# A ring of four raw weight buffers for the late products of a decoder layer, and new slots for those products

### What is the reference?

```python
proj = x @ w_in[l]
da_q, da_k, da_v, rw_cols, gate_cols = _split_cols(proj, IN_SPLITS)
...
y_da = o.reshape(B, S, DA_V) @ w_da_proj[l]              # attention's projection
...
y = _rwkv7_recurrence(r_h, heads(decay), k_h, v_h, -kk, kk * a_h)
...
y_rw = (y * g_out) @ w_rw_proj[l]

gate_a, gate_b = _split_cols(gate_cols, (D, D))
mixed = jax.nn.sigmoid(gate_a) * y_da + jax.nn.sigmoid(gate_b) * y_rw
x = _layer_norm(DN_ALPHA * x + mixed @ w_mix_out[l], ln1_g[l], ln1_b[l])

m = _layer_norm(mem, mem_ln_g[l], mem_ln_b[l])           # memory rows of the cross-attention
```

### What does the change do?

The raw tiles of the late products go through four buffers instead of two: the two raw ones, and two that lie in tensors that the features no longer need (`values_prev` and the first 1024 columns of `running_decay`). ScalarE issues the load of tile t + 5 (before t + 3) in tile t's slot. The slots of the products are no longer one behind the other: gate_a, gate_b and da are spread over the iterations 27 to 31 of the loop over groups (before: 27 to 30, each of which prepares the group after it) and over the four steps of the state behind the loop. The memory rows are turned before da instead of behind it, and their scaled form lies in the key rows of the next stage. The merge of gate_a with da goes to the last slot. The next stage's prefetch waits for gate_b alone. Cut to its core:

```diff
@@ -195,9 +195,10 @@
-    def __init__(self, nc, sem, items, raw_slots, slots):
+    def __init__(self, nc, sem, items, raw_slots, slots, wide_from=None, wide=0):
         self.nc, self.items, self.R, self.N = nc, items, raw_slots, slots
-        self.w_in = [sem(f"item_in{j}") for j in range(raw_slots)]
+        self.wide_from, self.wide = len(items) if wide_from is None else wide_from, wide
+        self.w_in = [sem(f"item_in{j}") for j in range(max(raw_slots, wide))]
         self.hi_out, self.lo_out, self.used = sem("high_ready"), sem("low_ready"), sem("item_used")
         self.order = [sum(it[2] is None for it in items[:n]) for n in range(len(items) + 1)]
@@ -220,24 +221,43 @@
         slot = self.order[n] % self.N
         return self.view(self.high, slot, shape), self.view(self.low, slot, shape)
+    def raw_slot(self, n):
+
+        w = n - self.wide_from
+        if w < 0:
+            return n % self.R, n // self.R
+        slot = w % self.wide
+        return slot, w // self.wide + (self.wide_from // self.R if slot < self.R else 0)
+
+    def raw_before(self, n):
+
+        w = n - self.wide_from
+        if w >= self.wide:
+            return n - self.wide
+        if w >= self.R:
+            return None
+        return n - self.R if n >= self.R else None
+
     def load(self, sp, n):
         src, shape, _ = self.items[n]
-        if n >= self.R:
-            sp.wait_ge(self.lo_out, n - self.R + 1)
-        sp.dma_start(self.view(self.raw, n % self.R, shape), src).then_inc(self.w_in[n % self.R], 16)
+        slot, _ = self.raw_slot(n)
+        if self.raw_before(n) is not None:
+            sp.wait_ge(self.lo_out, self.raw_before(n) + 1)
+        sp.dma_start(self.view(self.raw, slot, shape), src).then_inc(self.w_in[slot], 16)
     def hi(self, act, n):
         _, shape, targets = self.items[n]
-        act.wait_ge(self.w_in[n % self.R], 16 * (n // self.R) + 16)
+        slot, use = self.raw_slot(n)
+        act.wait_ge(self.w_in[slot], 16 * use + 16)
         if targets is None and self.order[n] >= self.N:
             act.wait_ge(self.used, self.order[n] - self.N + 1)
-        self.nc.scalar.copy(self.parts(n)[0], self.view(self.raw, n % self.R, shape)).then_inc(self.hi_out, 1)
+        self.nc.scalar.copy(self.parts(n)[0], self.view(self.raw, slot, shape)).then_inc(self.hi_out, 1)
...
@@ -693,9 +713,9 @@
             src, c0 = (tile_rows(d["w_da_proj"][0]), 0) if name == "da" else (w_in, GATE0 + D * (name == "gate_b"))
             at[name, k] = len(items)
             items.append((src[:, k:k + 1, c0:c0 + D], (1, D), None))
-        LATE_SLOT = [t + t // KT for t in range(len(LATE))]
-        AFTER_LAST = 2
-        split = Split(nc, sem, items, 2, 3)
+        LATE_SLOT = (2, 3, 5, 7, 8, 9, 12, 14) + (16, 17, 18, 20, 22, 24, 26, 27) + (36, 38, 39, 41, 42, 44, 45, 46)
+        MEM_TURN = (30, 33)
+        split = Split(nc, sem, items, 2, 3, at[LATE[0]], 4)
         split.take_raw(ctx)
         split.take_parts(ctx)
@@ -742,13 +762,14 @@
         own_read = sb("own_read", [P, 2, CHUNK])
         r_prev = sb("receptance_prev", [P, 2, OWN])
         vprev = sb("values_prev", [P, S])
+        split.raw += [vprev[:, :], run[:, :, :].rearrange("p c n -> p (c n)")[:, 0:S]]
         mem = nc.alloc_sbuf_tensor_at("mem_in_window", [P, MT_, D], F32, offset=key_at)
         attn_parts = [nc.alloc_sbuf_tensor_at("attn_" + part, [P, KT, OWN], F32R, offset=rate_at + 4 * S * j)
                       for j, part in enumerate(("high", "low"))]
-        mem_scaled_to = [x[:, :].rearrange("p (k n) -> p k n", n=MEM) for x in (rate, acc)]
+        mem_scaled_to = [late.keys[:, part, :].rearrange("p (k n) -> p k n", n=MEM) for part in range(2)]
         stats, moments, mem_rstd = sb("mem_stats", [P, 2, 6]), sb("mem_moments", [P, 2]), sb("mem_rstd", [P, MT_])
         gate_out, attn_hi, attn_lo, merged = sem("gate_out"), sem("attn_hi"), sem("attn_lo"), sem("merged")
         mem_in, mem_var, mem_rstd_out, mem_normed, mem_turned, mem_scaled, mem_hi = (
@@ -804,6 +825,11 @@
             return (n + 3) // 2 if n % 2 and (n + 3) // 2 < 2 * PAIRS else None
+        def feature_slot(ahead, slot):
+
+            i = min(ahead // G + 1, PAIRS)
+            return i, SLOTS * (ahead - G * (i - 1)) + slot
+
         GROUPS = G * PAIRS
         STATES = NC - 1
         READ, YS = 2 * P - CHUNK, P
@@ -864,8 +890,8 @@
                     elif i + 1 == PAIRS:
                         load_late(0, 1)
                     else:
-                        load_late(2, 4)
                         sp.wait_ge(feat_ready, 2 * PAIRS)
+                        load_late(2, 6)
                         sp.dma_start(mem[:, :, :], d["mem"][0].rearrange("(t p) n -> p t n", p=P)).then_inc(mem_in, 16)
                 elif i + 1 < PAIRS:
                     split.load(sp, at["V", i + 1])
@@ -878,7 +904,6 @@
                 if maps_in(n) is not None:
                     scatter(maps_in(n))
             split.wait_used(sp, at["gate_b", KT - 1])
-            split.wait_used(sp, at["da", KT - 3])
             late.prefetch(sp)
         def halves(half):
@@ -960,8 +985,9 @@
                     if name == "gate_a":
                         pe.wait_ge(feat_ready, 2 * PAIRS)
                     else:
-                        pe.wait_ge(gate_out, 1 + (name == "da"))
+                        pe.wait_ge(gate_out, 1)
                     if name == "da":
+                        pe.wait_ge(mem_scaled, 2)
                         pe.wait_ge(attn_lo, 1)
                 wh, wl = split.parts(n)
                 own = slice(OWN0, S)
@@ -976,7 +1002,7 @@
                 if part == 0:
                     pe.wait_ge(mem_normed, MT_)
-                    pe.wait_ge(merged, 1)
+                    pe.wait_ge(gate_out, 2)
                 else:
                     pe.wait_ge(mem_scaled, 1)
                 for j in range(KT // 2):
@@ -992,11 +1018,10 @@
             def fill(i, slot):
                 if i == PAIRS:
-                    slot -= AFTER_LAST
                     if slot in LATE_SLOT:
                         late_product(*LATE[LATE_SLOT.index(slot)])
-                    elif slot in (28, 31):
-                        turn_memory((slot - 28) // 3)
+                    elif slot in MEM_TURN:
+                        turn_memory(MEM_TURN.index(slot))
                     return
                 quarter, at_slot = slot // SLOTS, slot % SLOTS
                 if at_slot in UNIT_SLOTS:
@@ -1233,8 +1258,7 @@
                 back, front, ahead = n >= 0, n + 1 < GROUPS, n + 1
                 def fill_slot(slot):
-                    if front:
-                        fill(ahead // G + 1, SLOTS * (ahead % G) + slot)
+                    fill(*feature_slot(ahead, slot))
                 if back:
                     join16(n)
@@ -1309,6 +1333,7 @@
                 group(n)
             for j in range(4):
                 state_step(GROUPS - 1, j)
+                fill(*feature_slot(GROUPS + 1, j))
         @block.scalar
         def _(act):
@@ -1368,28 +1393,28 @@
             def late_step(slot):
                 t = LATE_SLOT.index(slot) if slot in LATE_SLOT else len(LATE)
-                if 4 <= t + 3 < len(LATE):
-                    split.load(act, at[LATE[t + 3]])
+                if 6 <= t + 5 < len(LATE):
+                    split.load(act, at[LATE[t + 5]])
                 if t + 2 < len(LATE):
                     split.hi(act, at[LATE[t + 2]])
-                if slot in (3, 5):
-                    t = (slot - 3) // 2
+                if slot in (5, 7):
+                    t = slot // 7
                     act.wait_ge(mem_var, t + 1)
                     chain.link(a.activation(mem_rstd[:, t:t + 1], moments[:, 1:2], ACT.Ln, bias=m.eps[:, 0:1]))
                     a.activation(mem_rstd[:, t:t + 1], mem_rstd[:, t:t + 1], ACT.Exp, scale=-0.5).then_inc(mem_rstd_out, 1)
-                elif slot == 4:
+                elif slot == 6:
                     act.wait_ge(feat_ready, 2 * PAIRS)
                     a.copy(attn_parts[0][:, :, :], m.attn_out[:, :, :]).then_inc(attn_hi, 1)
-                elif slot == 6:
+                elif slot == 8:
                     a.preload_act_table_set("sigmoid_and_others")
-                elif slot in (8, 17):
-                    name, dst = ("gate_a", sig) if slot == 8 else ("gate_b", lora)
+                elif slot in (15, 28):
+                    name, dst = ("gate_a", sig) if slot == 15 else ("gate_b", lora)
                     split.wait_used(act, at[name, KT - 1])
                     a.activation(dst[:, :], features, ACT.Sigmoid).then_inc(gate_out, 1)
-                elif slot in (29, 32):
-                    part = (slot - 29) // 3
+                elif slot in (31, 34):
+                    part = slot // 34
                     act.wait_ge(mem_turned, part + 1)
-                    split.wait_used(act, at["da", KT - 1])
+                    split.wait_used(act, at["gate_b", KT - 1])
```

(25 more changed lines are left out.)

### What does the profiler show before the change?

One profiled execution on the slowest core, in us unless ns is written; L12 is line 12 of the kernel. 1 busy time (PEld: TensorE's weight loads), 2 busy tenths in 40 slices (PEclk: granted clock), 3 DMA queues, 4 the chain that ended last, 5 costly groups with the idle time before them and its releaser, 6 DMA issues. The chain is left out here.

```text
span 1181.4 us, 29758 instructions; the slowest of 8 cores (1167.1 to 1181.4 us)
## 1 busy us (share of the span) xinstructions
PE 1041.1 (88%) x11208; PEld 789.2 (67%) x11208; DVE 611.6 (52%) x977; ACT 505.7 (43%) x780; POOL 259.5 (22%) x689
## 2 busy tenths in 40 slices
PE   5999999998698999999999999997775889869995
PEld 4877778787486666666666666665554567657774
DVE  2212455554272545545454545455544467558886
ACT  3211143433544434443434443433443455547774
POOL 1000000000025454544435544443410100000000
PEclk9999999999799899989899999988888799999998
DMA  8611321200343222212112122224556566739992
GB/s 194 167 36 37 76 71 37 72 19 1 74 123 70 42 41 43 40 36 42 35 23 43 38 41 38 41 39 140 146 159 195 200 207 227 262 123 283 308 326 81
DMA packets 147785, 123.34 MB, mean 104 GB/s; under 512 B 71216, under 2 KB 120128, under 8 KB 147648
## 3 DMA queue, kind: packets, MB, share of 16 engines
q1 hardware_dynamic: 142656, 104.22, 31.9%
q10 hardware_dynamic: 2880, 10.49, 3.0%
q0 software_dynamic: 2112, 6.75, 2.4%
HBM read 114.61 MB, written 6.83 MB: 103 GB/s over the span
## 5 line engine op out<-in xcount | busy, mean ns | idle before, releaser
L253 PE MATMUL PS<-x_high,high 128*128 128x512 f32 (+2 forms) x544 | 220.8, 406 | 5.3 <-DVE low L240 5.2
L254 PE MATMUL PS<-x_low,high 128*128 128x512 f32 (+2 forms) x544 | 201.0, 369 | 0.0
L255 PE MATMUL PS<-x_high,low 128*128 128x512 f32 (+2 forms) x544 | 200.7, 369 | 0.0
L240 DVE TENSOR_TENSOR low<-raw,high 128x1024 fp32r<-128x1024 f32 x75 | 92.0, 1227 | 160.5 <-ACT high L234 160.4
L253 PEld LDWEIGHTS PS<-x_high,high 128*128 128x128 f32 x544 | 104.5, 192 | 33.3 <-issue 11.2
L240 DVE TENSOR_TENSOR low<-late_raw,high 128x1024 fp32r<-128x1024 f32 (+1 forms) x91 | 107.7, 1195 | 34.5 <-ACT high L234 31.5
L234 ACT CAST high<-raw 128x1024 fp32r<-128x1024 f32 x75 | 78.9, 1053 | 108.6 <-PE PS L255 51.5
L1856 POOL TENSOR_TENSOR substitution_term<-blocks_inverted,blocks 64x15 f32<-64x15 f32 (+7 forms) x240 | 86.3, 360 | 164.5 <-DMA blocks<-maps_out 132.1
L255 PEld LDWEIGHTS PS<-x_high,low 128*128 128x128 f32 x544 | 105.1, 193 | 17.9
L234 ACT CAST high<-late_raw 128x1024 fp32r<-128x1024 f32 (+1 forms) x91 | 93.3, 1032 | 47.7 <-PE PS L255 47.3
L254 PEld LDWEIGHTS PS<-x_low,high 128*128 128x128 f32 x544 | 105.4, 194 | 10.3 <-issue 0.5
(11 more groups left out here) (290 smaller groups left out, 1930.2 us busy)
## 6 DMA issues: line engine op xcount, KB each, us to landing
raw<-in_w_in SPq DMA_DIRECT2D x55, 512.0 KB, 4.6
late_raw<-in_w_ffn_in SPq DMA_DIRECT2D x31, 512.0 KB, 8.3
late_raw<-in_w_ffn_out SPq DMA_DIRECT2D x16, 512.0 KB, 9.6
late_raw<-in_w_ckv SPq DMA_DIRECT2D x14, 512.0 KB, 7.9
raw<-in_w_in ACTq DMA_DIRECT2D x12, 512.0 KB, 4.2
more_raw<-in_w_ffn_in SPq DMA_DIRECT2D x9, 512.0 KB, 6.4
raw<-in_xT SPq DMA_DIRECT2D x8, 512.0 KB, 8.7
maps_out<-update_maps SPq DMA_DIRECT2D x32, 128.0 KB, 2.6
```

The costliest lines, as they stand in the source:

```text
L240: self.nc.vector.tensor_tensor(low, self.view(self.raw, n % self.R, shape), high, ALU.subtract).then_inc(self.lo_out, 1)
L253: mm(out, left[0], right[0], start=start, stop=False)
L254: mm(out, left[0], right[1], start=False, stop=False)
L255: return mm(out, left[1], right[0], start=False, stop=stop)
```

### How fast was the old version?

| what | value |
| --- | --- |
| time, median of 3 runs | 1191.92 us (1190.73 to 1192.58) |
| the profiled execution's own time | 1183.16 us |
| its span on the slowest core (core 5) | 1181.4 us |
| spans of all cores | 1167.1 to 1181.4 us |
| TensorE busy, share of the span | 1041.1 us, 88% |
| VectorE busy | 611.6 us, 52% |
| ScalarE busy | 505.7 us, 43% |
| loads of `raw` from w_in, issued by the ScalarE queue | 12 of 512 KB, 4.2 us to landing |

### Did it help?

Faster: a run takes 0.97% less time than it did.

The kernel took 1180.16 us (median of 4 runs, 1179.09 to 1182.71) against 1192.10 us for the kernel before, a ratio of 0.9903 (95% interval 0.9888 to 0.9918): 11.9 us faster where 20 had been forecast, and inside the forecast range. Run again later, beside new runs of the kernel before, the same kernel took a median of 1171.93 us against 1186.65 us, with a ratio of 0.9866 (0.9777 to 0.9955). Ratios and mean spans in this document leave out the slow executions, in which some cores showed a lower granted clock and the whole took over 1.5% longer than the fastest of the same kernel.

The account below looks back on a forecast made before the run. TensorE was taken to lack weights, not to be the limit, from about 800 to 920 us. Savings of 13 + 7 + 4 + 2 - 6 = 20 us gave 1172 us, range 1162 to 1182.

Parts of the forecast that it names:

- The bottleneck: From about 800 to 920 us TensorE, idle 34.7 of 120 us, lacks weights because two raw buffers load one product ahead.
- Step 1: In the late products, four buffers remove TensorE's 13.1 us wait for subtractions and about 7 of 9.9 us for joined blocks.
- the 4 us of the last group: Gain from eight projection products filling pauses in the last group, one of 3.70 us, and the state's last steps.
- the 6 us of costs: Set against the gain: memory rows queueing 2 us, products in the last steps and merge 3 us, prefetch conflict 1 us.
- the longer tail: At the end of the stage, products in the last steps and the merge behind them add 3 us.
- the meeting with the prefetch: The next stage's prefetch meets the last projection tiles, costing 1 us.
- Step 2: TensorE's 3.7 us stall at 816 us stays, since the third tile is still loaded only at about 810 us.
- Step 3: Eight products in the last group and final state steps fill pauses, gaining about 4 us; last-step products and merge cost 3.
- Step 4: Fewer pauses in the late products should mend the granted clock, 0.85 against 0.99, saving 2 us.
- Step 5: The next stage's loads start about as early against its products, so it should not give the gain back.

### Why the prediction had the direction right and the size too large

**Main cause.** The kernel got faster because TensorE waits far less for weight tiles while it multiplies the gates and the attention's projection. The mean over eight cores of TensorE's idle time between the first gate product and the last stage fell from 35.7 us to 25.1 us (27.1 us in a second profile of the same kernel), and that stretch from 117.5 us to 104.0 (107.1). With the four raw buffers alone, everything else as before, the stretch was 107.8 us and the mean span of the timed runs 10.2 us shorter; with the new slots alone (and the earlier memory rows and the new wait of the prefetch that go with them), two buffers as before, the stretch was 113.0 us and the spans 8.1 us shorter. Both together gave 13.0 us (1176.5 to 1163.5 us, mean spans of the later comparison, on another chip). That the two parts overlap is read from these spans: 10.2 + 8.1 is 18.3. Part of the excess is clock: in 5 of the 14 runs of the old kernel that the two single gains are measured against, and in none of the runs set against them, two cores had a mean clock near 0.93. Without such runs on either side the three gains are 9.0, 6.9 and 13.0 us. Both parts work on the same late tiles: the ring makes them early, the slots make them needed later.

**The bottleneck was named rightly.** The prediction read from ScalarE's 32.4 us of waiting for raw tiles that weights were missing, and that what stands behind a late tile in an engine's order is late too. The case shows it in small: a copy of 0.36 us on ScalarE, standing behind a cast that had waited 9.86 us for its tile, held TensorE for 5.47 us. The Trainium skill says in "TensorE: Matmul & The Clock Gate", section "Architectural detail: the array is 16× 32×32, not 1× 128×128", that ScalarE and VectorE are strictly first in, first out; by that rule every such copy pays for the tile ahead of it, and the timeline agrees with its 5.47 us.

**Step 1, the removed waits, taken at 13 + 7 us.** This is the term that was mis-sized: 8.7 us came of the 20 (6.8 in the second profile). TensorE's waits in the stretch, as means of eight cores in us, the sums taken before rounding:

| kernel | low parts of tiles | joined blocks | ScalarE's copy of the inverse | turned inverses | sum |
| --- | --- | --- | --- | --- | --- |
| before | 11.9 | 7.5 | 3.9 | 3.5 | 26.8 |
| ring of four alone | 6.2 | 7.2 | 4.7 | 2.7 | 20.8 |
| new slots alone | 0.7 | 6.5 | 5.5 | 9.6 | 22.2 |
| after | 1.6 | 4.9 | 4.8 | 6.9 | 18.1 |
| after, a second time | 3.1 | 4.6 | 5.5 | 6.8 | 20.0 |

The wait for low parts did go, 10.3 us. The wait for the joined blocks fell only by 2.6 us, where 7 of 9.9 had been counted. The 9.9 us of core 5 held 2.0 us from ahead of the stretch, and its longest part, 3.70 us, was the pause of the last group, where no tile is being waited for. So only 4.2 us of the 9.9 were there for the tiles to give. The 7 us reach into the pause, which the prediction also took as the ground for the 4 us of the last group. And a wait that the sum did not have at all grew, for the turned inverses, by 3.3 us. It grew with the new slots and not with the ring alone. The old slots put 7 or 8 products into each of three groups, the new ones 5, so less other work stands between the steps of the recurrence's chain. That this is the reason is likely and was not tested by itself.

Of the 6 us of costs set against the gain, one shows as forecast: VectorE now waits 3.0 us for the memory rows (4.3 in the second profile, means of eight cores), and did not before. How much of this reached TensorE is not known. The costs of the longer tail and of the meeting with the prefetch can't be told apart in these profiles.

**Step 2, the stall that stays.** The prediction left one long wait for the third tile standing. It stayed, at the same length: ScalarE's longest wait for a tile was 8.3 us before and 8.3 us after as a mean of the cores (8.4 and 9.9 us on core 5), and TensorE's waits for ScalarE's copy of the inverse, most of them behind that tile, grew by 0.9 us.

**Step 3, the last group's pauses, taken at +4 us against 3 us for a longer tail.** Eight products of the same size put into the last group of the old kernel kept TensorE busy for 11.3 us, or 1.4 us each as estimated, and made the stretch 6.6 us longer, so its pauses swallow 4.7 us. The estimate of 4 us was close, apart from being in part the joined blocks' wait again. The new slots on top of the ring brought 3.8 us in one profile (107.8 to 104.0 us) and 0.7 us in the other (107.1).

**Step 4, the clock, taken at 2 us.** TensorE's busy time for the same work fell by 2.8 us (81.8 to 79.0; 80.0 in the second profile), and the mean granted clock of the stretch rose from 0.84 to 0.88 (0.86). The size was right. The reason given, fewer pauses, is seen in places: on core 0 the end of the old kernel's stretch ran at 0.50 from 896.1 to 912.1 us, TensorE busy for 9.4 of 16 us, and the new kernel's at 1.00 from 888.6 to 900.6 us, busy for 10.9 of 12. But with the ring alone the busy time was 78.4 us at a mean clock of 0.85, so the mean clock and the busy time don't go together, and what the filled last group is worth in clock was not measured.

**Step 5, the last stage gives nothing back.** The first profile seemed to refute it: 263.2 us against 256.0 us, at a clock of 0.90 against 0.95. The second profile of the same kernel answered it: six cores at 255.1 to 257.1 us, two at 266 and 267 us, and between 1090 and 1140 us one core at a granted clock of 0.81 while another on the same die had 1.00. The step held as far as the kernel goes. The Trainium skill names such a level in "TensorE: Matmul & The Clock Gate", Part 1, section "Seeing it yourself": besides the two usual states a limiter of peak current takes a whole die to 13/16 of the full clock, 81.2%. The figure of 0.81 agrees. That the whole die goes together doesn't: cores 4 and 5 had 0.81 and core 6 had 1.00 in the same stretch, and the measurement decides.

**What this did to the measured 11.9 us.** All four timed runs of the new kernel in the first comparison had a mean clock over the cores of 0.944 to 0.948 and mean spans of 1169.8 to 1172.8 us. The five later runs had 0.957 and 1163.5 us on average. So the first comparison holds the new kernel at the lower clock, and that alone is nearly 8 us of span, if chips do not differ otherwise. Whether the old kernel's timed runs beside it had the same is not on record. The later comparison, at 13.0 us of span, is the fairer size of the gain, still under 20.

**What stays open.** What brings on the level of 0.81 in some executions was not found. A pause of 14.6 us ahead of the last stage, put into the new kernel, went with a last stage of 257.7 us, but the kernel without a pause reached the same length, and a pause of about 7 us only cost its 6.7 us. The profiles don't divide the 11.9 us of the first comparison exactly either: the old kernel's profiled execution took 1183.16 us, 9 us under the median of its timed runs, so the two first profiles differ by less than the medians do.

### What carries over to other kernels?

When an engine waits for a resource, count each wait once and ask of each whether it stands behind that resource at all: here a pause of 3.7 us in the recurrence's own chain, behind no tile, stood in the rows of one term of the sum and was the ground of another. Work that fills a gap in one place is missing in another: with the products spread out, TensorE's wait for the turned inverses doubled, from 3.5 to 6.9 us. Try more buffers and later use of the data each by itself, as both may cure the same lateness and their gains need not add. And before explaining a stage that the change doesn't touch, compare its cores with one another, look at the clocks of every timed run, and take the same kernel once more: a "give-back" of 7 us was the state of the clock in some executions.

### What did the runs show of the hardware that was not expected?

- The granted clock has a level between 1.2 and 2.4 GHz: 0.81 over 50 us of dense matmuls on one core, while another core of the same die had 1.00. There the first core issued 213 matmuls and the other 228, and the stage took 267.1 us against 255.1 us. It came on pairs of cores, 4 and 5 in one execution of the new kernel, 2 and 3 in one with the new slots alone, and in spells on all eight cores in the first profile of the new kernel.
- A pause ahead of dense work bought no clock that showed. About 7 us of rest ahead of the last stage cost 6.7 us of the mean span, and the stage took 256.8 us, against 255.1 to 257.1 us on the six undisturbed cores without the rest.
- Spreading the same two-buffer loads over more time left ScalarE waiting for them as long as before (34.3 against 32.4 us on core 5), while TensorE's wait for the products' tiles fell from 13.1 to 1.2 us and the kernel got faster.
